# Routing of a two-layer mixture of experts: tile counts by one scan, fills placed earlier, first gathers indexed straight from the list

### What does this kernel compute?

```python
def routed_experts(xf, expert, weight, w_gate, w_up, w_down):
    ...
    order = jnp.argsort(e_flat)
    e_sorted = e_flat[order]
    counts = jnp.bincount(e_flat, length=N_EXPERTS)
    padded = (counts + EXPERT_BLOCK - 1) // EXPERT_BLOCK * EXPERT_BLOCK
    pad_end = jnp.cumsum(padded)
    pad_start = pad_end - padded
    start = jnp.cumsum(counts) - counts
    dest = pad_start[e_sorted] + jnp.arange(A) - start[e_sorted]
    ...
    def expert_block(args):
        xe, e = args
        return (jax.nn.silu(xe @ w_gate[e]) * (xe @ w_up[e])) @ w_down[e]
    yb = lax.map(expert_block, (xb, block_expert)).reshape(P, D)
    out = jnp.zeros((T + 1, D), jnp.float32).at[slot_tok].add(yb.astype(jnp.float32) * slot_w[:, None])
    return out[:T].astype(xf.dtype)

def hier_moe(h, wg1, bg1, wg2, bg2, w_gate, w_up, w_down):
    ...
    gp, gidx = lax.top_k(g_prob, 1)
    e_sel = jnp.take_along_axis(e_logit, gidx[:, :, None], axis=1)[:, 0]
    ev, eidx = lax.top_k(e_sel, TOP_K)
    weight = jax.nn.softmax(ev, axis=-1) * gp
    expert = gidx * EXPERTS_PER_GROUP + eidx
    return routed_experts(xf, expert, weight, w_gate, w_up, w_down).reshape(B, S, D)

def reference(...):
    for i in range(DEPTH):
        h = rms_norm(x, ...)
        x = x + diff_attention(...)    # layer 0; multiscale_pool(...) in layer 1
        h = rms_norm(x, ffn_norm[i])
        x = x + hier_moe(h, ...)
    return x
```

### Which lines change?

Three edits to the routing, done once in each layer. The mask that goes into the rank products is written with expert outermost and token tile innermost; one scan over 256 elements, multiplied by a constant row that is 0 at each expert's first tile, gives the inclusive counts. It takes the place of a copy, a fill and eight additions. The triangular constant is lowered by one, so that the rank product subtracts the current tile's own count from the inclusive one. The two fills stand ahead of the wait for the list products, and the second covers half of what it did. The first two gathers take their indices from the list itself, with no copy ahead of them, and the counts that the later gathers and scatters wait for are lower by two.

```diff
-    c[:, C_TRI:C_TRI + P] = np.triu(np.ones((P, P)), 1)
+    c[:, C_TRI:C_TRI + P] = np.triu(np.ones((P, P)), 1) - 1.0
...
+        same_expert = sb("same_expert", [P, NE * NT])
...
+            link(nc.vector.memset(same_expert[:], 1.0))
+            link(nc.vector.memset(same_expert[:].rearrange("p (e i) -> p e i", i=NT)[:, :, 0:1], 0.0))
...
-                nc.vector.tensor_tensor(out=t256[3], in0=one, in1=two, op=ALU.add).then_inc(masks, 1)
+                nc.vector.tensor_tensor(out=t256[3].rearrange("p a b -> p (a b)").rearrange("p (e i) -> p i e", i=NT),
+                                        in0=one, in1=two, op=ALU.add).then_inc(masks, 1)
...
-                before, in_tile, pos = t256[4], t256[5], t256[6]
-                r(nc.vector.tensor_copy(in_tile, psum[:, 3584:3584 + 256].rearrange("p (a b) -> p a b", a=NT)))
-                r(nc.vector.memset(before[:, 0, :], 0.0))
-                for i in range(1, NT):
-                    r(nc.vector.tensor_tensor(out=before[:, i, :], in0=before[:, i - 1, :], in1=in_tile[:, i - 1, :],
-                                              op=ALU.add))
-                cnt, ntile, upto, tmpc = (counts[:, j, :] for j in range(4))
-                r(nc.vector.tensor_tensor(out=cnt, in0=before[:, NT - 1, :], in1=in_tile[:, NT - 1, :], op=ALU.add))
-                tt(pos, before, psum[:, 3072:3072 + 256].rearrange("p (a b) -> p a b", a=NT), ALU.add)
+                through, pos = t256[4].rearrange("p a b -> p (a b)"), t256[6]
+                r(nc.vector.tensor_tensor_scan(out=through, data0=same_expert[:], data1=psum[:, 3584:3584 + 256],
+                                               initial=0.0, op0=ALU.mult, op1=ALU.add))
+                through = through.rearrange("p (e i) -> p i e", i=NT)
+                cnt = through[:, NT - 1, :]
+                ntile, upto, tmpc = (counts[:, j, :] for j in range(1, 4))
+                tt(pos, through, psum[:, 3072:3072 + 256].rearrange("p (e i) -> p i e", i=NT), ALU.add)
...
+                nc.vector.memset(hiddenT, 0.0)
+                nc.vector.memset(view(E0, 2, QW), 0.0)
+
                 dve.wait_ge(listed, once)
...
                 r(nc.vector.tensor_copy(row_at, even_int))
-                nc.vector.memset(hiddenT, 0.0)
-                nc.vector.memset(view(E0, 4, QW), 0.0)
                 r(nc.vector.tensor_scalar(gather_all, row_at, 2.0, quarter, ALU.mult, ALU.add))
...
-                gather(0, 0, 3)
-                gather(1, 1, 4)
+                for b in range(2):
+                    nc.gpsimd.indirect_dma_start(
+                        out=x_rows[b], out_offset=None, in_=normed_dram[l],
+                        in_offset=bass.IndirectOffsetOnAxis(ap=gather_all[:, b:b + 1], axis=0),
+                        bounds_check=last_quarter, oob_is_err=False).then_inc(m.rows_in[b], 16)
                 for b in range(2):
                     pool.wait_ge(m.staged, b + 1)
-                    gather(2 + b, b, 5 + b)
+                    gather(2 + b, b, 3 + b)
...
-                        gather(g + 2, b, g * 2 + 3)
+                        gather(g + 2, b, g * 2 + 1)
...
-                        scatter(g - 2, b, g * 2 + 4)
+                        scatter(g - 2, b, g * 2 + 2)
...
-                    scatter(pairs * 2 + b - 2, b, pairs * 4 + b + 3)
+                    scatter(pairs * 2 + b - 2, b, pairs * 4 + b + 1)
```

### What did one profiled run look like?

The page is one execution under the profiler, slowest core; times in us unless marked ns, Lnnn a source line. Parts: engine busy times, 40 slices in busy tenths (PEclk is TensorE's granted clock), DMA queues, the critical chain, the costliest instruction groups (busy, mean ns, idle before and its releaser), DMA issues. The chain is left out here.

```text
span 2358.1 us, 53125 instructions
## 1 busy us (share of the span) xinstructions
PE 2077.4 (88%) x21322; PEld 1168.1 (50%) x21323; DVE 709.1 (30%) x1540; ACT 436.3 (19%) x1309; POOL 460.9 (20%) x754
## 2 busy tenths in 40 slices
PE   6999999999978498999899976999939999999982
PEld 2444555555545255555455543444535555555541
DVE  1345555555554411111111115143241111111113
ACT  2223233233332011111111112021001111111110
POOL 1000000000000133443334430000013344434321
PEclk9999999999989699999999997999959999999996
DMA  9656556455402689999999407000075979999995
GB/s 323 229 199 237 210 207 223 178 188 187 164 24 97 245 336 413 417 412 409 397 415 367 182 32 312 0 3 33 30 304 228 396 297 401 419 413 412 409 407 239
DMA packets 153173, 612.87 MB, mean 260 GB/s; under 512 B 20392, under 2 KB 22656, under 8 KB 134672
## 3 DMA queue, kind: packets, MB, share of 16 engines
q1 hardware_dynamic: 129072, 572.18, 61.7%
q0 software_dynamic: 18272, 33.98, 4.0%
q10 hardware_dynamic: 5760, 5.75, 0.7%
HBM read 589.52 MB, written 36.97 MB: 266 GB/s over the span
## 5 line engine op out<-in xcount | busy, mean ns | idle before, releaser
L824 PE MATMUL psum<-arena 128*32 128x256 f32 x11264 | 669.0, 391 | 55.7 <-issue 40.9
L824 PEld LDWEIGHTS psum<-arena 128*32 128x32 f32 x11264 | 374.0, 113 | 299.0 <-issue 110.5
L670 PE MATMUL psum<-arena 128*128 128x512 f32 x1024 | 458.3, 601 | 1.8 <-DVE arena L1173 0.9
L837 PE MATMUL psum<-arena 128*32 128x256 f32 x5696 | 341.0, 379 | 1.2 <-ACT arena L1101 1.2
L1490 DVE TENSOR_TENSOR arena<-arena,psum 128x128 f32<-128x128 f32 x176 | 50.6, 288 | 926.9 <-ACT arena L1098 926.9
L670 PEld LDWEIGHTS psum<-arena 128*128 128x128 f32 x1024 | 193.2, 193 | 224.0 <-issue 223.5
L837 PEld LDWEIGHTS psum<-arena 128*32 128x32 f32 x5696 | 192.9, 110 | 115.5 <-ACT arena L1101 1.6
L1599 POOL DMA_INDIRECT arena<-normed,gather_now x182 | 190.6, 1047 | 146.7 <-POOL gather_now L1595 144.7
L1577 POOL MEMSET scatter_now<- 128x1 int32 x4 | 0.3, 102 | 1091.7 <-DVEq L358 1091.7
L1611 POOL DMA_INDIRECT expert_out<-arena,scatter_now x178 | 182.2, 1023 | 145.4 <-POOL scatter_now L1608 136.2
L595 PE MATMUL psum<-const,arena 128*128 128x128 f32 x664 | 125.9, 302 | 68.0 <-DVE arena L1483 32.6
(11 more groups left out here) (157 smaller groups left out, 1373.9 us busy)
## 6 DMA issues: line engine op xcount, KB each, us to landing
arena<-in_w_gate SPq DMA_DIRECT2D x64, 2048.0 KB, 11.0
arena<-in_w_up SPq DMA_DIRECT2D x64, 2048.0 KB
arena<-in_w_down SPq DMA_DIRECT2D x64, 2048.0 KB, 11.2
arena<-in_w_qkv SPq DMA_DIRECT2D x48, 2048.0 KB, 8.2
arena<-in_w_o SPq DMA_DIRECT2D x14, 2048.0 KB, 8.0
arena<-expert_out SPq DMA_DIRECT2D x16, 1024.0 KB, 10.1
arena<-in_x SPq DMA_DIRECT2D x4, 1024.0 KB, 10.3
normed<-arena ACTq DMA_DIRECT2D x8, 512.0 KB, 7.3
```

Source lines behind the costliest of these rows:

```text
L670: last = nc.tensor.matmul(product_bank(unit), src[:, c, :], w_ring[loaded % RING][:, c, :], start=c == 0, stop=c == KD - 1)
L824: last = nc.tensor.matmul(psum[T * q:T * (q + 1), BANK * GATE_UP:BANK * GATE_UP + 2 * QF], xT[:, k % 2, T * (k // 2):T * (k // 2 + 1)], pa ...
L837: last = nc.tensor.matmul(psum[T * q:T * (q + 1), BANK * DOWN:BANK * DOWN + QW], hiddenT[:, T * c:T * (c + 1)], wslot[b][2][:, c, QW * q:Q ...
```

### How fast was the old version?

| what | value |
|---|---|
| time, median of 3 | 2362.3 us (2352.63 to 2362.32) |
| profiled execution, its time and span | 2360.04 us, 2358.1 us |
| TensorE busy | 2077.4 us, 88% of the span |
| VectorE busy | 709.1 us, 30% |
| ScalarE busy | 436.3 us, 19% |
| GpSimd busy | 460.9 us, 20% |
| HBM traffic over the span | 266 GB/s |

### What did the forecast say?

One dependent chain (VectorE routes, TensorE waits, first gathers must land) was taken to bound the kernel before the expert phase; 3.9 us in layer 0 plus 4.9 in layer 1 gave 8.8 us, so 2353.5 us, range 2346 to 2361.

### Faster or slower?

The kernel needs nearly the same time, 0.28% less.

| | before | after |
|---|---|---|
| time, median of 22 runs each | 2362.13 us (2352.63 to 2367.51) | 2354.22 us (2349.33 to 2360.1) |
| profiled execution, time and span | 2360.04 us, 2358.1 us | 2353.81 us, 2352.0 us |
| VectorE busy, instructions | 709.1 us, 1540 | 706.9 us, 1524 |
| GpSimd busy, instructions | 460.9 us, 754 | 460.3 us, 750 |
| TensorE busy | 2077.4 us | 2074.3 us |

The ratio after to before is 0.9972, with a 95% interval of 0.9964 to 0.998: about 6.6 us less, between 4.7 and 8.5 us. This ratio is not the quotient of the two medians, which differ by 7.9 us; the 7.9 us lie within the interval too.

A forecast was written before the change was run, and what follows sets the result against it.

The forecast's parts named there:

- What bounds the kernel there, and whether the shift arrives: Routing to expert phase: one dependent chain holds everything; refills wait for TensorE's first tiles, so the shift passes through both layers.
- The counts: Count block in each layer's routing: one 256-element scan, estimated at 0.7 us, replaces about 2.4 us, saving 1.7 us per layer.
- The fills: Between two index instructions in each layer: hidden ahead of the wait for the list products, they save 1.16 us.
- The gathers: First two gathers per layer: dropping each copy saves 1.0 us; one counts in layer 0, both in layer 1 (2.0 us).
- The hope for the clock: First expert tile: a shorter pause might keep TensorE's clock up, some 3 us each.
- The way to the other side: First expert tiles: closer gathers disturb the weight stream, tiles run longer at low clock, ending at 2368 us; no separate chance.

### Why was the prediction right in direction and too large in size?

**The main cause.** The kernel is about 6.6 us faster (2354.22 against 2362.13 us, ratio 0.9972 with an interval of 0.9964 to 0.998) because the chain of dependent steps from the routing to the first expert product is shorter, by 2.27 us in layer 0 and 2.96 us in layer 1 in the two traces. The 5.2 us lie within the interval of the time. With 10.1 us added to that chain in each layer the kernel took about 22 us more (17 to 27) than the changed one, so what is added to this chain reaches the end of the program, at least 17 of the 20.2 us.

A single trace would not show a gain of this size in its span. The spans of the two traces differ by 6.1 us, but the mixer of layer 0 ended 2.6 us later in the changed kernel, and the experts of layer 1, from their first product to the first read of their results, took 551.9 us instead of 555.7 us. The three traces with the new counts have 550.5 to 552.3 us there, the three without them 553.0 to 555.7 us. Whether that is more than scatter is not shown: the kernel with the counts alone gained at most 3.8 us by its time, and 2.3 us of that stand in the chain.

**What bounds the kernel there, and whether the shift arrives: right.** The prediction said that VectorE, GpSimd and TensorE work one after another here, and that the weight traffic, which fills the expert phase behind it, does not hide the gain, since the refills wait for the first tiles. In layer 1 the first refill was issued 66.9 us after the routing began before the change and 63.1 us after it; of these 3.8 us the earlier start of the first expert product makes 3.0 us, and its shorter run the rest. The lengthened routing shows the same by the time of the whole kernel.

**The counts: mechanism right, term too large.** The counts of the preceding token tiles were to take one scan instead of a copy, a fill and eight additions. The forecast was 1.7 us per layer; with the counts alone the list products started 1.3 us earlier in each layer. The scan of 256 elements took 0.69 us, as estimated. Not counted was the new layout: the mask, now written with a distance of 8 elements, took 0.62 us instead of 0.43, and the addition that reads the counts in that layout 0.61 instead of 0.42. So the stretch from the counts to their first use became 1.51 us shorter and not 1.7, and 0.2 us were lost at the mask. On the scan the Trainium skill, "DVE: opcode table, instruction layouts, handler registers and perf-mode slots", section 6, "Datapath and trigger behaviour", states that the built-in tensor_tensor_scan runs at half throughput. The traces agree: from 32 to 256 elements a scan grows from 0.22 to 0.69 us, 2.1 ns per element, and an addition from 0.19 to 0.42 us, 1.0 ns per element. On the layout the Trainium skill, "SBUF — State Buffer", section "Door 1: The DMA port swizzle", says that consecutive accesses to one 16-byte line run at full bandwidth and that each step to a new line pays. The mask's write, 32 bytes from element to element, agrees in direction; no run here varied the distance.

**The fills: right.** Two fills of buffers stood between the instructions that make the indices, and were moved ahead of the wait for TensorE's list products. The forecast was 1.16 us per layer. With the fills alone, the stretch from the first index instruction to the first gather fell from 4.38 to 3.29 us, 1.09 us. The fills ran inside TensorE's list products and delayed nothing.

**The gathers: the step that failed.** The first two gathers of each layer were to start without the small copy of their indices on GpSimd. The forecast was 1.0 us for each of the gathers that count, one in layer 0 and two in layer 1, 3.0 us in all, because the profile puts 0.81 us of GpSimd's idle time ahead of the gather down to the copy, which itself takes 0.19 us. At the first gather that pause is for the most part not the copy's: with the gathers alone changed, 1.05 us still pass from the start of the last index instruction to the first gather, where it was 1.39 us. So 0.34 us was won on the first gather. On the second the traces show another 0.7 us, since the gathers follow each other after 1.36 instead of 2.05 us. In layer 1 about half of the sum was lost again, which the forecast had put at nothing: the rows of the second gather arrive later after their issue. In the three kernels with the copies they were staged (taken on by VectorE) 7.1 to 7.4 us after it, in the two without them 7.9 (the changed kernel) and 8.2 us (the gathers alone), while the first experts' weights arrive at some 415 GB/s. In the changed kernel the term is thus 0.34 us in layer 0 and 1.0 less 0.56, about 0.5 us, in layer 1: 0.8 us where 3.0 had been forecast.

The whole, in us over both layers, forecast and traced:

| term | forecast | traced |
|---|---|---|
| counts | 3.4 | 2.6 |
| fills | 2.3 | 2.2 |
| gathers | 3.0 | 0.8 |
| list products at another clock, and remainders of 0.1 | 0 | -0.4 |
| sum (forecast as stated; its terms rounded less give 8.7) | 8.8 | 5.2 |

The sum of 8.8 us lies just outside the measured 4.7 to 8.5 us, while the predicted 2353.5 us is close to the measured 2354.22 us. The nearness of the two is partly luck: the chain gave 3.6 us less than forecast, and the time came down by 1.4 us (by the ratio) to 2.7 us (by the medians) more than the chain gave, which the runs do not explain.

**The hope for the clock: not borne out.** The prediction thought that a shorter pause of TensorE might keep its clock up in the first tile, some 3 us each, which stood outside its sum. The granted clock still fell towards the lower of its two levels (1.2 GHz, 0.50 in the rows) while TensorE had nothing to do, and was not yet back when the first tile began: in layer 0 it was 0.58 over 823.0 to 829.0 us before the change, and 0.64 over 822.9 to 829.0 us after it, with TensorE busy all that time. The first tile's gate and up products did take 6.2 and 5.8 us before and 5.6 and 4.9 us after, but over six traces of six kernels they took 4.7 to 6.2 us in no order with the length of the pause; the two that changed only the fills or only the gathers had 5.1 and 4.8 us in layer 0. No part of the gain is put down to it. It may still account for the 1.4 us between the 5.2 us of the traces and the 6.6 us of the time, which the interval covers as well; that stays open.

**The way to the other side: half of it happened.** The prediction's case against itself was that closer gathers disturb the weight stream, and the first tiles run longer at the low clock. Closer gathers did not disturb the weight stream in a way that shows (the long stretch of layer 1 ran at DMA share 0.94, 381 GB/s, against 0.95 and 384 GB/s). It was the gathers that were held back. That the weight stream did it is likely but not shown apart from the gathers' closeness to each other: in layer 0, where the DMA share is 0.05, the first gather's rows are staged 2.8 us after its issue, in layer 1 beside the stream 6.1 to 7.4 us after it, over the six traces.

**What the runs can't show.** By time none of the three parts alone is told from no change (ratios 0.9995, 0.9991 and 0.9988, all intervals holding 1). Their sizes rest on the traces, where the same stretch has the same length in both layers and in each kernel that has the part; the arrival of the second gather's rows is the exception, with a scatter of 0.3 us in either group. The three ratios multiply to 0.9974, close to the 0.9972 of the whole change, but with their intervals that is a weak check.

### What carries over to other kernels?

An idle time that the profile puts down to the instruction before, such as the 0.8 us between a small copy and the gather that reads it, is not all won by removing that instruction: look for a place where the consumer starts without it, and take only the difference. When a change of layout makes one instruction of many, price the strided reads and writes on both sides of it as well. Work that nothing waits for soon belongs into a wait that is there anyway; that was the part of this change that gave what it promised.

### What did the runs show of the hardware?

- An indirect gather on GpSimd is issued 1.05 to 1.18 us after the start of the VectorE instruction that makes its indices, with nothing between them. That is 0.88 us after its end, where it was 1.22 us with a copy of the indices between. One gather follows another after 1.36 us (about 1.03 us of work and 0.30 us of pause).
- The rows of the first gather are staged 2.8 us after its issue in layer 0 of the changed kernel, where the memory traffic is low (DMA share 0.05), and 7.0 us after it in layer 1 beside the weight stream (DMA share 1.02, all engines full). Those of the second gather take 7.1 to 8.2 us there, over the five kernels without the longer routing, and 6.2 us in the one with it, where the DMA share was 0.96.
- On VectorE 256 float32 elements written 8 elements apart took 0.62 us, and 0.43 us side by side; an addition that reads them so took 0.61 us, and 0.42 us side by side.
- TensorE's 128 list products took 5.7 to 6.7 us, for the same work. The granted clock was 0.50 ahead of them and rose to 1.00 while they ran: 5.76 us in layer 0 of the kernel before, at 0.67 over 807 to 813 us, and 6.64 us in layer 1 of the changed one, at 0.55 over 1746 to 1753 us. That scatter, up to 1.0 us, is as large as some parts of this change.
